# Attention worked off in pairs of heads, on both halves of the array, instead of one head at a time

### Which function is being tuned?

```
def gqa_attend(q, k, v):            # per head: softmax(q k^T / 8) v
    ...
o_l = lax.map(lambda qq: gqa_attend(qq, keys, vals), qb)      # latent queries see latent and context keys
o_c = gqa_attend(q_c..., k_c, v_c)                            # context queries see context keys, first layer only
...
s_w = einsum('bqhd,bqwhd->bhqw', q_r, k_w) * scale + bias_r   # neighbourhood: a window, and all context keys
s_c = einsum('bqhd,bchd->bhqc', q_r, k_c) * scale
p = softmax(concatenate([s_w, s_c], axis=-1))
...
y_l = concatenate([oa_l, ob[:, n_ctx:], on_l], axis=-1) @ w_out[i]
```

### What does the change do?

Items are taken two at a time. Of the attention heads a pair takes one from each key head, so that the two stand on partitions 0 to 63 and 64 to 127 of the same block of queries; local pairs are neighbours. The products of the scores alternate between the two heads, as do those of the values, whose outputs now go to the two halves of the partitions; the inverse sums go to columns of their own. TensorE's order is transposes of the first item, scores of the next pair, transposes of the second item, values of the pair before. ScalarE makes both copies of a pair before the exponentials of the next; VectorE alternates copies and maxima. The loops over two tiles are unrolled into one run. Exponentials and transposed blocks get four buffers each; the local scores are written to the buffer of the exponentials. The normalisation becomes one operation over 128 partitions in place of two over 64, and the rows of the output weights are reordered on the way in.

```diff
@@ attend, TensorE @@
-    TURN = 2
-    items, groups = TURN * N_ITEM, TURN * N_ITEM // 4
+    pairs, groups = tiles * N_ITEM // 2, tiles * N_ITEM // 4
+    halves = [slice(0, HD), slice(HD, P)]
...
+        n, part = m % N_ITEM, m % 2
+            return n // 2, 0, lambda kt: g.qkv[:, kt, A_W + A_KVW + part * HD:A_W + A_KVW + (part + 1) * HD]
...
-                pe.wait_ge(staged_lo, i * 2 * TURN + 2)
-                scores(0)
-                scores(1)
-                for m in range(items):
-                    turns(m)
-                    if m >= 1:
-                        values(m - 1)
-                    if m + 2 == N_ITEM:
-                        pe.wait_ge(staged_lo, i * 2 * TURN + 4)
-                    if m + 2 < items:
-                        scores(m + 2)
-                values(items - 1)
+            def scores(p):
+                if p:
+                    pe.wait_ge(exped, 2 * p)
+                if p % (N_ITEM // 2) == 0:
+                    pe.wait_ge(staged_lo, 2 * (2 * p // N_ITEM) + 2)
+                u = 2 * p // N_ITEM % 2
+                for c in range(0, keys, 512):
+                    cols = slice(c, min(c + 512, keys))
+                    for n, (qs, ks) in enumerate(((b.q_hi, b.k_hi), (b.q_lo, b.k_hi), (b.q_hi, b.k_lo))):
+                        for m in (2 * p, 2 * p + 1):
+                            q, kblk, _ = head(m)
+                            mm = pe.matmul(b.sc_ps[:, m % 2, cols], qs[halves[m % 2], u, q, :], ks[halves[m % 2], kblk, cols],
                                           start=(n == 0), stop=(n == 2))
+                mm.then_inc(scored, 1)
...
+            def values(p):
+                k = p // 2
+                pe.wait_ge(copied_a, 2 * p + 2)
+                pe.wait_ge(copied_b, 2 * p + 2)
+                if p % 2 == 0 and k >= 2:
+                    pe.wait_ge(normed, k - 1)
+                for kt in range(key_tiles):
+                    for m in (2 * p, 2 * p + 1):
+                        pe.matmul(b.o_ps[halves[m % 2], k % 2, p % 2, :], head(m)[2](kt), b.pT[:, m % 4, kt, :],
                                  start=(kt == 0), stop=(kt == key_tiles - 1))
+                pe.wait_ge(inverted, p + 1)
+                for m in (2 * p, 2 * p + 1):
+                    mm = pe.matmul(b.o_ps[halves[m % 2], k % 2, 2 + p % 2, :], b.inv[:, m:m + 1].to_broadcast([P, HD]), g.ident,
                                   start=True, stop=True)
+                if p % 2:
+                    mm.then_inc(valued, 1)
+            scores(0)
+            for p in range(pairs):
+                turns(2 * p)
+                if p + 1 < pairs:
+                    scores(p + 1)
+                turns(2 * p + 1)
+                if p:
+                    values(p - 1)
+            values(pairs - 1)
...
@@ attend, ScalarE @@
-                for m in range(items):
-                    act.wait_ge(turned, i * 2 * items + 2 * m + 1)
-                    act.activation(b.pT[:, m % 2, 0:ka, :], b.pt_ps[:, 0, 0:ka, :], ACT.Copy).then_inc(copied_a, 1)
-                    if m + 1 < items:
-                        exp(m + 1)
-                    if m >= 4 and m % 4 == 0:
-                        keep_rows(m // 4 - 1)
-                keep_rows(groups - 1)
+                more = p + 1 < pairs
+                copy(2 * p)
+                if p >= 3 and p % 2:
+                    keep_rows((p - 3) // 2)
+                copy(2 * p + 1)
+                if more:
+                    exp(2 * p + 2)
+                    exp(2 * p + 3)
+                u = 2 * p // N_ITEM + 1
+                if 2 * p % N_ITEM == 4 and 2 <= u < tiles:
+                    stage(u)
...
@@ attend, VectorE @@
-                maximum(0)
-                stage(1)
-                for m in range(items):
-                    if m + 1 < items:
-                        maximum(m + 1)
-                    dve.wait_ge(turned, i * 2 * items + 2 * m + 2)
-                    dve.tensor_copy(b.pT[:, m % 2, ka:key_tiles, :], b.pt_ps[:, 1, 0:kb, :]).then_inc(copied_b, 1)
-                    dve.reciprocal(b.inv[:, m:m + 1], b.total[:, m:m + 1]).then_inc(inverted, 1)
-                    if m >= 5 and m % 4 == 1:
-                        normalise(m // 4 - 1)
+            def normalise(k):
+                tile, blk = first + k * 4 // N_ITEM, (0, 2, 6)[k % (N_ITEM // 4)]
+                dve.wait_ge(rows_kept, k + 1)
+                dve.tensor_tensor(g.mixT[:, blk:blk + 2, tile * P:(tile + 1) * P],
+                                  b.o_ps[:, k % 2, 0:2, :], b.inv_rows[:, k % 2, :, :], ALU.mult).then_inc(normed, 1)
...
+                more = p + 1 < pairs
+                copy(2 * p)
+                if more:
+                    maximum(2 * p + 2)
+                copy(2 * p + 1)
+                if more:
+                    maximum(2 * p + 3)
+                dve.wait_ge(exped, 2 * p + 2)
+                dve.reciprocal(b.inv[:, 2 * p:2 * p + 2], b.total[:, 2 * p:2 * p + 2]).then_inc(inverted, 1)
+                if p >= 3 and p % 2:
+                    normalise((p - 3) // 2)
+                u = 2 * p // N_ITEM + 1
+                if 2 * p % N_ITEM == 4 and 2 <= u < tiles:
+                    stage(u)
+            for k in range((pairs - 2) // 2, groups):
...
-                normalise(groups - 1)
-                assert link.n == per, (link.n, per)
-        b.e = a.sb("at_e", [P, 2, T])
-        b.s = a.sb("at_s", [P, 2, T])
-        b.pT = a.sb("at_pT", [P, 2, NT, P])
-        b.mx, b.negmax = (a.sb("at_" + n, [P, 2 * N_ITEM]) for n in ("mx", "negmax"))
-        b.total, b.inv = (a.sb("at_" + n, [P, 2 * N_ITEM]) for n in ("total", "inv"))
-        b.inv_rows = a.sb("at_inv_rows", [HD, 2, 4, P])
-        "w_out": f["w_out"],
+        b.e = a.sb("at_e", [P, 4, T])
+        b.pT = a.sb("at_pT", [P, 4, NT, P])
+        b.inv_rows = a.sb("at_inv_rows", [P, 2, 2, P])
+    paired = f["w_out"].reshape(DEPTH, D // HD, HD, D)
+    paired = paired[:, [0, 4, 1, 5, 2, 6, 3, 7] + list(range(A_HEADS, D // HD))].reshape(DEPTH, D, D)
+        "w_out": paired,
```

More of the change, by code:

```diff
@@ L661, in head @@
     def head(m):
-        n = m % N_ITEM
+        n, part = m % N_ITEM, m % 2
         if n < A_HEADS:
-            v = n // A_GROUP
-            return n % A_GROUP, v * HD, 0, lambda kt: g.qkv[:, kt, A_W + A_KVW + v * HD:A_W + A_KVW + (v + 1) * HD]
+            return n // 2, 0, lambda kt: g.qkv[:, kt, A_W + A_KVW + part * HD:A_W + A_KVW + (part + 1) * HD]
         h = n - A_HEADS
-        return A_GROUP + h // 2, (h % 2) * HD, 1 + h // 2, lambda kt: g.vn[:, kt, h * HD:(h + 1) * HD]
+        return A_GROUP + h // 2, 1 + h // 2, lambda kt: g.vn[:, kt, h * HD:(h + 1) * HD]
     @block.tensor
@@ L672, in _ @@
         with when(pe):
[L673 to L681, removed]
-                                           start=(n == 0), stop=(n == 2))
[L683 to L705, removed]
@@ new lines, in turns @@
+            def turns(m):
+                pe.wait_ge(exped, m + 1)
+                for kt in range(key_tiles):
+                    if kt == 0 and m > 0:
+                        pe.wait_ge(copied_a, m)
+                    if kt == ka and m > 0:
+                        pe.wait_ge(copied_b, m)
+                    half, j = (0, kt) if kt < ka else (1, kt - ka)
+                    mm = pe.transpose(b.pt_ps[:, half, j, :], b.e[:, m % 4, kt * P:(kt + 1) * P], g.ident)
+                    if kt in (ka - 1, key_tiles - 1):
+                        mm.then_inc(turned, 1)
@@ L706, in values @@
+            def values(p):
[4 more added lines that the diff above has]
+                    pe.wait_ge(normed, k - 1)
+                for kt in range(key_tiles):
+                    for m in (2 * p, 2 * p + 1):
+                        pe.matmul(b.o_ps[halves[m % 2], k % 2, p % 2, :], head(m)[2](kt), b.pT[:, m % 4, kt, :],
                                   start=(kt == 0), stop=(kt == key_tiles - 1))
-                    pe.wait_ge(inverted, i * items + m + 1)
@@ L709, in values @@
-                    mm = pe.matmul(b.o_ps[HD:P, m // 4 % 2, m % 4, :], b.inv[:, m:m + 1].to_broadcast([P, HD]), g.ident,
+                pe.wait_ge(inverted, p + 1)
+                for m in (2 * p, 2 * p + 1):
+                    mm = pe.matmul(b.o_ps[halves[m % 2], k % 2, 2 + p % 2, :], b.inv[:, m:m + 1].to_broadcast([P, HD]), g.ident,
                                    start=True, stop=True)
-                    if m % 4 == 3:
-                        mm.then_inc(valued, 1)
-                pe.wait_ge(staged_lo, i * 2 * TURN + 2)
@@ new lines, in exp, with keep_rows @@
+            def exp(m):
+                act.wait_ge(maxed, m + 1)
+                src, scale = (b.e[:, m % 4, 0:keys], 1.0) if is_local(m) else (b.sc_ps[:, m % 2, 0:keys], SCALE)
+                act.activation(b.e[:, m % 4, 0:keys], src, ACT.Exp, bias=b.negmax[:, m:m + 1], scale=scale,
+                               accum_out=b.total[:, m:m + 1]).then_inc(exped, 1)
+            def keep_rows(k):
```

(87 more changed lines are left out.)

### What does the profiler show before the change?

One profiled execution on the slowest core, in us unless ns is written; L12 is line 12 of the kernel. 1 busy time (PEld: TensorE's weight loads), 2 busy tenths in 40 slices (PEclk: granted clock), 3 DMA queues, 4 the chain that ended last, 5 costly groups with the idle time before them and its releaser, 6 DMA issues. The chain is left out here.

```text
span 3185.6 us, 56081 instructions
## 1 busy us (share of the span) xinstructions
PE 2618.6 (82%) x23076; PEld 2056.0 (65%) x23076; DVE 1946.2 (61%) x2343; ACT 1349.7 (42%) x1506; POOL 517.5 (16%) x394
## 2 busy tenths in 40 slices
PE   3699899679575999999914998993896679999994
PEld 0599776378464677777601998782884547777772
DVE  0433555656525899899811443556555379899984
ACT  1211444323222677777612212442332256677773
POOL 0202000144112011111010111001431302111102
PEclk8899897589795999999957998996997689999996
DMA  9220000000315999999757210000003569999993
GB/s 386 97 89 8 24 0 1 4 3 4 125 54 216 348 390 374 386 384 382 283 203 306 76 47 24 1 0 4 4 4 138 212 239 382 383 381 387 378 377 135
DMA packets 119856, 576.52 MB, mean 181 GB/s; under 512 B 12205, under 2 KB 35501, under 8 KB 70189
## 3 DMA queue, kind: packets, MB, share of 16 engines
q1 hardware_dynamic: 112488, 548.46, 44.6%
q0 software_dynamic: 7168, 25.17, 3.4%
HBM read 537.85 MB, written 38.90 MB: 181 GB/s over the span
## 5 line engine op out<-in xcount | busy, mean ns | idle before, releaser
L2042 ACT ACTIVATE ff_w_hi<-ff_w_raw 128x2048 fp32r<-128x2048 f32 x376 | 720.0, 1917 | 309.2 <-PE ex_gp L1966 128.0
L2089 DVE TENSOR_TENSOR ff_w_lo<-ff_w_raw,ff_w_hi 128x2048 fp32r<-128x2048 f32 x376 | 835.4, 2283 | 14.0 <-ACT ff_w_hi L2042 14.0
L2111 POOL DMA_INDIRECT summed<-ex_ye,ex_sent x32 | 90.7, 2836 | 919.5 <-issue 683.6
L1960 PE MATMUL ex_up<-ff_w_hi,ex_xe_hi 128*96 128x512 f32 x512 | 204.3, 399 | 5.9 <-ACT ff_w_hi L2042 5.9
L1960 PE MATMUL ex_gp<-ff_w_hi,ex_xe_hi 128*96 128x512 f32 x512 | 205.3, 401 | 3.3 <-DVE ex_xe_lo L2144 3.3
L1960 PE MATMUL ex_yp<-ff_w_hi,ex_hidT_hi 128*96 128x512 f32 x512 | 204.0, 398 | 3.7 <-DVE ex_hidT_lo L2144 3.7
L1961 PE MATMUL ex_yp<-ff_w_hi,ex_hidT_lo 128*96 128x512 f32 x512 | 203.3, 397 | 0.0
L1961 PE MATMUL ex_gp<-ff_w_hi,ex_xe_lo 128*96 128x512 f32 x512 | 202.9, 396 | 0.0
L1961 PE MATMUL ex_up<-ff_w_hi,ex_xe_lo 128*96 128x512 f32 x512 | 202.1, 395 | 0.0
L583 PE MATMUL pj_ps<-pj_w_hi,pj_hT_hi 128*128 128x256 f32 (+1 forms) x576 | 163.8, 284 | 3.4 <-DVE pj_w_lo L509 3.4
L583 PE MATMUL pj_ps<-pj_w_hi,pj_hT_lo 128*128 128x256 f32 (+1 forms) x576 | 162.6, 282 | 0.0
(11 more groups left out here) (316 smaller groups left out, 6105.8 us busy)
## 6 DMA issues: line engine op xcount, KB each, us to landing
ff_w_raw<-w_e_gate SPq DMA_DIRECT2D x128, 1024.0 KB, 6.8
ff_w_raw<-w_e_up SPq DMA_DIRECT2D x128, 1024.0 KB, 9.9
ff_w_raw<-w_e_down SPq DMA_DIRECT2D x128, 1024.0 KB, 8.3
mod_w<-w_mod SPq DMA_DIRECT2D x8, 4096.0 KB, 30.0
pj_w<-w_in SPq DMA_DIRECT2D x20, 1024.0 KB, 5.4
fm<-w_mod SPq DMA_DIRECT2D x4, 4096.0 KB, 23.2
mo_w<-w_out SPq DMA_DIRECT2D x2, 4096.0 KB, 17.5
stream<-ff_h SPq DMA_DIRECT2D x16, 512.0 KB, 2.6
```

What stands on the lines that cost most here:

```text
L1960: pe.matmul(out[:, half, :], hi(2 * q + i), w_hi[:, i, cols], start=(q == 0 and i == 0), stop=False)
L2042: act.activation(f.w_hi[:, n % HI_SLOTS, :, :], f.w_raw[:, n % RAW_SLOTS, :, :], ACT.Copy).then_inc(s.hi, 1)
L2089: eng.tensor_tensor(f.w_lo[:, n % HI_SLOTS, :, :], f.w_raw[:, n % RAW_SLOTS, :, :], f.w_hi[:, n % HI_SLOTS, :, :].bitcast(F32), ALU.subtra ...
L2111: pool.indirect_dma_start(g.summed[:, :], bass.IndirectOffsetOnAxis(sent[:, u:u + 1], 0), ye[:, u, :], None, compute_op=ALU.add).then_inc( ...
```

### What were the times without the change?

| | before |
|---|---|
| median of 3 runs | 3190.76 us |
| the profiled execution: time, span | 3187.31 us, 3185.6 us |
| mean granted TensorE clock | 0.884 |
| busy: TensorE, VectorE, ScalarE | 2618.6, 1946.2, 1349.7 us |
| first scores of the latent block, layer one | 333.59 us |
| first scores of the second loop of it | 428.74 us |
| window 331.20 to 497.40 (latent): TensorE busy, clock | 157.61 us, 0.92 |
| window 497.40 to 569.00 (end of latent, context): TensorE busy, clock | 64.61 us, 0.68 |
| maximum of 128x768 from PSUM (VectorE) | 0.957 us |
| bias multiply-add 128x512, scaling 128x256 (VectorE) | 0.692, 0.414 us |
| copy of 3 blocks: ScalarE, VectorE | 0.491, 0.558 us |
| exponential of 128x768, and the reading of its sum (ScalarE) | 0.901, 0.193 us |

### What was predicted before the run?

TensorE was taken to set the pace in the latent attention. Savings of 29 us a layer and 15 in the context stage made 73, less 29 for the clock: 44 saved, 3147 us, range 3112 to 3192.

### Did it help?

Faster: a run takes 3.0% less time than it did.

| | before | after |
|---|---|---|
| median, timed together (4 runs each) | 3189.99 us | 3091.31 us (3090.52 to 3093.95) |
| ratio, 95% interval | | 0.9695 (0.9678 to 0.9712) |
| span of the profiled execution, mean clock | 3185.6 us, 0.884 | 3088.8 us, 0.887 |
| layer one: first latent scores to first context scores | 333.59 to 524.13: 190.5 us | 333.20 to 486.74: 153.5 us |
| layer one: first context scores to first product of the next stage | 524.13 to 593.66: 69.5 us | 486.74 to 530.22: 43.5 us |

What follows compares the result with a forecast made beforehand.

Steps and rivals of the forecast that it cites:

- That TensorE set the pace and halves would share: Latent attention: TensorE sets the pace; row halves run side by side, so a pair's work falls from 7.0 to 4.3 us.
- The new loop from exponential to exponential: Latent pairs: score buffers refilled together only after both exponentials; about 5.5 us an attention pair, about 7.7 a local one.
- The seam: Between a layer's two latent loops: the new start goes away, saving about 11 us.
- The step that failed: the clock: Latent tiles: a quarter of the time falls to 1.2 GHz, at 52 us a tile; each layer gives back 14.6 us.
- The context stretch: Context attention stage, once: stays at 1.2 GHz, a pair costs TensorE 8.6 us there, and the change saves 15 us.
- The way to the other side: Clock low through all latent tiles: each layer loses 29 us, context gives 15, about 3234 us; chance of slower 0.11.

### Why was the prediction right in its direction and wrong in its size?

The prediction was 3147 us, 44 us of gain, with 3112 as the lowest of its range. Measured were 3091.3 us, 98.7 us of gain.

**The main cause.** Two heads' products, placed on different halves of TensorE's array, run at the same time: the scores of two heads take 1.26 us, where one head's took 1.24. With the scores of both heads put on one half and the values of both on one half, one head behind the other, and with sizes, counts, waits and the order of the parts as changed, two heads' scores took 2.30 us and the kernel 3183.3: 92 of the 98.7 us go with this sharing. Of these, 87 lie in the two latent stretches, which took 196.3 and 203.0 us without sharing, against 153.5 and 158.8. The scores carry most of it: with them alone on one half the latent stretches took 184.2 and 190.8 us, and the kernel 3166.8.

**That TensorE set the pace and halves would share: right.** The prediction took sharing for row halves from a stage that showed it for column quarters: 32 products over four quarters in 3.68 us, against 1.88 us for four that it called whole ones. Those four are only two columns wide (128*2 in their row) and all on the same columns; they show what products cost one behind the other, which is all that the comparison needs. A pair's work was put at 4.3 us; after the change it is 1.26 + 1.6 + 1.68 = 4.5.

**The new loop from exponential to exponential: right, a little too long.** Both score buffers are refilled together, so the scores wait for the second exponential, and TensorE's last idle time in each pair ends with it. Predicted were 5.5 us for an attention pair and 7.7 for a local one; measured 5.1 and 7.24, or 7.78 with the staging of a tile. The prediction added durations and hand-overs one behind the other, but in the trace VectorE's copy and its second maximum each start 0.08 to 0.09 us before the record of the operation ahead of them ends: the second exponential started 2.81 us after the scores, not 3.0, and its sum was read at 3.8, not 4.1. A tile takes 35.5 to 36 us, not 37.4; with its start and end a latent stretch gained 37.0 us in the first layer and 38.4 in the second, not 29. So of the 57 us by which the stretches gained more than predicted, 17.4 are here.

**The seam: right.** The prediction put the new start between a layer's two latent loops at 11 us. Drawing the latent loops into one chain, with single heads as before, took 22.5 us off (3168.3 against 3190.8), 11 us in each of two layers. This doesn't add up with the sharing: with pairs in one chain but without sharing, the kernel took 3183.3 us, 15 more than single heads in one chain. Of these two kernels the one in pairs is 33.6 us slower in the latent stretches and 21.7 us faster in the context stretch. In local pairs it is the worse order, 8.3 us against 7.0, since VectorE's work stands between two sets of scores; in attention pairs it is slightly better, 6.72 against 7.0. In the latent stretches it pays only because the products share.

**The step that failed: the clock.** The prediction let a quarter of the latent time fall to 1.2 GHz, since TensorE would be busy for only 78% and 56% of the pairs, and took 29 us off for it. That cost did not come. The mean granted clock of the first layer's latent stretch was 0.90, against 0.93 before; of 153.5 us that is 20% at the lower level, 31 us. But 16 us of it is the start (333 to 349 us at 0.50), which the kernel before paid twice, once in each loop (26 us). In the other 137.5 us some 15 were at the lower level, 11% and not a quarter. After 352 us all attention pairs of the first layer ran at the upper level (5.1 us each). In local pairs, with two idle stretches of 0.9 and 1.7 us in 7.24, the clock held in some and fell in others (0.62 and 0.78 in two of them), but they wait for VectorE, and these two took 8.2 and 7.8 us instead of 7.24. So the lower clock came mostly where it was cheap. The prediction charged a whole tile at the lower level with 52 us, mostly for attention pairs of 8.6; past the starts a single attention pair ran partly there, the one at 2018.8 us in the second layer, with 6.07 us instead of 5.1 at a clock of 0.72. Why the clock held in the attention pairs, no run shows.

**The context stretch: too small a gain.** The prediction let the whole stretch stay at 1.2 GHz and saved 15 us there. A pair did take 3.65 us at that level, but after 14 us the clock rose and pairs took 2.64. The stretch gained 26.1 us, 11 more than predicted. Little of this gain needs the sharing: without it the stretch took 47.6 us, 4.1 more. The three misses are the gap: 29 + 17.4 + 11 = 57.4 us, where the stretches gained 101.5 - 44 = 57.5 more than predicted; 4.7 us of it went elsewhere, as the rest of the profiled kernel is that much longer. The 29 us are the whole charge; what the lower clock did cost lies in the measured stretches, and so in the 17.4.

**The way to the other side**, a low clock through all latent tiles and 3234 us, did not come about: in the changed kernel the lower level held for about a fifth of the latent stretches.

Left open: what makes the clock rise in the context stretch. It rose with the halves shared, with one head's products ahead of the other's, and with scores and values on one half; it did not with the scores alone on one half (4.29 us a pair), in the kernel before, or with single heads in one chain. Each was profiled once. With only the scores on one half the mean clock of all four executions was 0.876 to 0.879, against 0.884 to 0.890 in the ten with scores and values there, which speaks against chance; but no run was made for the cause.

### What carries over to other kernels?

Where two independent products each use half of the array's rows or columns, put them on opposite halves and issue them in turn: here 64-row scores of two heads cost what one head's did. Before doing so, work out the loop that is left, since buffers that were refilled one by one are now refilled together; in local pairs that loop was 7.24 us, against 7.0 for two items before. A clock that may fall should be charged only in the pieces where TensorE is the limit, at the price of those pieces.

### What did the runs show of the hardware that was not expected?

By the starts in the records, products on different halves start out of the program's order. With one head's products all ahead of the other's, the second head's first product started at 420.50 us, 0.01 us behind the third product of the first head (420.49) and so ahead of the first head's other three, and the two heads' scores took 1.83 us, between the 1.26 of products in turn and the 2.30 of one half. The kernel before shows it as well, in its timeline, where the line of the inverse sums (L709) stands behind all twelve passes of the values (L705) in the program:

```profile
347.93 1.20 PE L705 MATMUL at_o_ps<-at_pT,qkv 128*64 128x128 f32 x9
...
348.86 0.32 PE L709 MATMUL at_o_ps<-cst,at_inv 128*64 128x128 f32 x1
348.97 0.27 PE L705 MATMUL at_o_ps<-at_pT,qkv 128*64 128x128 f32 x1
...
349.02 0.27 PE L709 MATMUL at_o_ps<-cst,at_inv 128*64 128x128 f32 x1
349.08 0.38 PE L705 MATMUL at_o_ps<-at_pT,qkv 128*64 128x128 f32 x2
```

Nine passes of the values, then one of the inverse sums in the other column half, then the last three. The Trainium skill, in "TensorE: Matmul & The Clock Gate", section "Packing small matmuls — row/col tiling", says that matmuls start and end in program order; by these starts they do not, across halves. The Trainium skill's "TensorEngine Tiling (Array Packing)", section "Theoretical Speedup", gives up to 2x for a dimension of 64 or less; the scores here went from 2.30 us on one half to 1.26 on two, 1.83x, which agrees.

A TensorE that the records show busy nearly all the time can stay at 1.2 GHz: in the kernel before, the context stretch did so from 528 to 582 us, busy for 52.9 of 54.0 us. The local pair at 437.0 us of the changed kernel held 2.4 GHz with TensorE busy for 4.7 of 7.3 us.
